# Start of a decoder layer on eight cores: squares of x moved to ScalarE, the halo in two pieces, the first weights in halves, another order of reads and steps

**Profile.** The page is one execution under the profiler, slowest core; times in us unless marked ns, Lnnn a source line. Parts: engine busy times, 40 slices in busy tenths (PEclk is TensorE's granted clock), DMA queues, the critical chain, the costliest instruction groups (busy, mean ns, idle before and its releaser), DMA issues.

```text
span 307.7 us, 5985 instructions; the slowest of 8 cores (304.6 to 307.7 us)
## 1 busy us (share of the span) xinstructions
PE 300.9 (98%) x2383; PEld 290.8 (95%) x2383; DVE 241.8 (79%) x443; ACT 177.4 (58%) x319; POOL 73.9 (24%) x53
## 2 busy tenths in 40 slices
PE   8889999999999999999999999999999999999996
PEld 6789989879999999999999999999999999999996
DVE  1896797898997985999999999999999984444410
ACT  2872875858566764866765765765665643333310
POOL 1700000000000000655645746646644000000000
DMA  6956762243653654466565556555655669776400
GB/s 173 287 198 203 229 185 68 70 136 125 210 179 105 201 206 144 136 207 193 178 207 163 180 182 198 186 178 187 192 172 168 173 165 257 217 210 204 130 19 17
DMA packets 16839, 52.61 MB, mean 171 GB/s; under 512 B 1795, under 2 KB 4140, under 8 KB 16812
## 3 DMA queue, kind: packets, MB, share of 16 engines
q1 hardware_dynamic: 16768, 52.18, 54.8%
q10 hardware_dynamic: 44, 0.05, 0.1%
HBM read 51.16 MB, written 1.06 MB: 170 GB/s over the span
## 4 chain that ended last, share of the span: by engine, by line
PE 88%; DVE 7%; DMA 2%; issue 1%; ACT 0%; SPq 0%; DVEq 0%
PE psum L516 28%; PE psum L518 27%; PE psum L517 27%; DMA x_gains<-x 2%; DVE w_lo L412 2%; DVE u_lo L988 1%; PE psum L649 1%; PE psum L605 1%; PE psum L531 1%; PE psum L626 1%; DVE w_lo L949 1%; DVE scratch L1033 1%; DVE scratch L1043 1%; DVE g_lo L1047 0%; DVE scratch L1025 0%
## 5 line engine op out<-in xcount | busy, mean ns | idle before, releaser
L516 PE MATMUL psum<-u_hi,w_hi 128*128 128x258 f32 (+2 forms) x496 | 145.7, 294 | 2.3 <-DVE w_lo L949 1.3
L518 PE MATMUL psum<-u_hi,w_lo 128*128 128x258 f32 (+2 forms) x496 | 142.1, 287 | 0.0
L517 PE MATMUL psum<-u_lo,w_hi 128*128 128x258 f32 (+2 forms) x496 | 141.7, 286 | 0.0
L747 ACT ACTIVATE w_hi<-w_raw 128x1024 fp32r<-128x1024 f32 (+1 forms) x91 | 93.6, 1034 | 35.6 <-PE psum L518 30.5
L412 POOL TENSOR_TENSOR w_lo<-w_raw,w_hi 128x512 fp32r<-128x512 f32 x40 | 66.1, 1672 | 152.4 <-ACT w_hi L747 152.4
L412 DVE TENSOR_TENSOR w_lo<-w_raw,w_hi 128x1024 fp32r<-128x1024 f32 (+1 forms) x71 | 85.0, 1204 | 21.0 <-ACT w_hi L747 20.9
L516 PEld LDWEIGHTS psum<-u_hi,w_hi 128*128 128x128 f32 x496 | 94.6, 191 | 5.5 <-DVE w_lo L949 1.6
L517 PEld LDWEIGHTS psum<-u_lo,w_hi 128*128 128x128 f32 x496 | 95.2, 192 | 0.4
L518 PEld LDWEIGHTS psum<-u_hi,w_lo 128*128 128x128 f32 x496 | 94.8, 191 | 0.0
L516 PE MATMUL psum<-g_hi,w_hi 128*128 128x256 f32 (+1 forms) x240 | 67.4, 281 | 0.0
L518 PE MATMUL psum<-g_hi,w_lo 128*128 128x256 f32 (+1 forms) x240 | 67.2, 280 | 0.0
(11 more groups left out here) (125 smaller groups left out, 211.9 us busy)
## 6 DMA issues: line engine op xcount, KB each, us to landing
w_raw<-w_main SPq DMA_DIRECT2D x70, 512.0 KB, 4.3
w_raw<-w_down SPq DMA_DIRECT2D x16, 448.0 KB, 4.4
w_raw<-w_down SPq DMA_DIRECT2D x8, 512.0 KB, 4.3
bias<-bias_rows SPq DMA_DIRECT2D x2, 512.0 KB, 6.4
out<-h SPq DMA_DIRECT2D x8, 128.0 KB, 4.3
x_gains<-x SPq DMA_DIRECT2D x3, 260.0 KB, 8.9
x_gains<-x SPq DMA_DIRECT2D x1, 504.0 KB, 10.1
x_gains<-x SPq DMA_DIRECT2D x1, 264.0 KB, 7.1
```

The lines of the kernel that those rows point to most:

```text
L516: pe.matmul(o, hi, a_hi, start=first, stop=False)
L517: pe.matmul(o, hi, a_lo, start=False, stop=False)
L518: return pe.matmul(o, lo, a_hi, start=False, stop=last)
L747: act.activation(w_hi[:, u % SLOTS, 0:n], w_raw[:, u % RAW_SLOTS, 0:n], ACT.Copy).then_inc(w_hi_done, 1)
```

**Old kernel.**

| what | value |
|---|---|
| time, median of 3 runs (lowest to highest) | 308.59 us (308.51 to 308.71) |
| the profiled execution's own time | 309.71 us |
| its span on the slowest core (all cores) | 307.7 us (304.6 to 307.7) |
| busy in the span: PE, DVE, ACT, POOL | 300.9, 241.8, 177.4, 73.9 us |
| busy from 14 to 18 us: PE, DVE, ACT, POOL | 2.56, 4.00, 3.08, 1.97 us |
| busy from 18 to 22 us: PE, DVE, ACT, POOL | 4.00, 4.00, 2.63, 0.00 us |
| DVE busy from 40 to 60, 60 to 80, 80 to 100 us | 17.00, 17.79, 17.35 of 20 us each |
| DMA share and rate from 10 to 14 us | 0.97, 290 GB/s |
| six splits of 512 weight columns on DVE (L949), shortest, median, longest | 673, 678, 2349 ns |
| sum of the squares of x on DVE (L994 to L1001), first to last | 22.07 to 25.48 us |

**Reference program.**

```python
u = rms_norm(h, norm_mix_g[l])                  # x * rsqrt(mean(x * x) + eps) * g
proj = jnp.einsum('bsd,de->bse', u, w_in[l])    # 1024 -> 2304 columns
...                                             # gate_b, gate_c, hc, q, k, v are cut from proj
y_conv = gate_b * causal_dwconv(gate_c * hc, conv_w[l])
...                                             # attention over the last 128 keys, with sinks and bias
h = h + jnp.einsum('bse,ed->bsd', y, w_out[l])
...                                             # rms_norm, w_up, causal_dwconv, silu(g) * val
h = h + jnp.einsum('bsf,fd->bsd', jax.nn.silu(g) * val, w_down[l])
```

**Patch.** The squares of x leave GpSimd: ScalarE makes them, one instruction for each pair of x tiles and one for the halo. The halo was rounded and split tile by tile (eight instructions on ScalarE and eight on VectorE). Now VectorE multiplies it by the gains in two pieces of four tiles, ScalarE rounds each piece and VectorE makes each rest. The first three units of weights are read in halves, each with a semaphore of its own, the first pair of x is read ahead of the first half unit, and x and halves alternate. The steps of the start get places in the list of the first phase. TensorE gets two more warm-up matmuls (`FILL`) ahead of the third k tile of unit 0. The table `MOVED` has other entries, which shift later steps of the first phase too.

```diff
 WARM_UPS = 9
 WARM_AGAIN = 5
+FILL = {2: 2}
...
-BIAS_AFTER = 1
-
 X_STEP = 2
-START_LOADS = (("w", 0), ("x", 0), ("x", 1), ("w", 1), ("x", 2), ("x", 3), ("halo", 0), ("w", 2))
-START_DATA = ((0, 0), 0, 1, (0, 1), 2, 3, (1, 0), (1, 1), 4, 5, 6, 7, 8, 9, 10, 11, (2, 0), 12, 13, 14, 15, (2, 1))
+START_LOADS = (("x", 0), ("half", 0), ("half", 1), ("x", 1), ("half", 2), ("x", 2), ("half", 3), ("x", 3),
+               ("halo", 0), ("half", 4), ("half", 5))
+
+START_HI = (("half_hi", 0), ("x_hi", 0), ("x_hi", 1), ("copy_rows", 0), ("half_hi", 1), ("x_hi", 2), ("x_hi", 3),
+            ("half_hi", 2), ("half_hi", 3), ("x_hi", 4), ("x_hi", 5), ("x_hi", 6), ("x_hi", 7), ("square_x", 0),
+            ("square_x", 1), ("halo_hi", 0), ("half_hi", 4), ("halo_hi", 1), ("half_hi", 5), ("square_x", 2),
+            ("square_x", 3), ("square_halo", 0))
+
+START_REST = (("half_rest", 0), ("x_rest", 0), ("x_rest", 1), ("copy_halo_bias", 0), ("half_rest", 1), ("x_rest", 2),
+              ("x_rest", 3), ("half_rest", 2), ("half_rest", 3), ("x_rest", 4), ("x_rest", 5), ("x_rest", 6),
+              ("x_rest", 7), ("halo_scale", 0), ("halo_scale", 1), ("halo_rest", 0), ("half_rest", 4),
+              ("halo_rest", 1), ("half_rest", 5), ("make_gains", 0))
...
-MOVED = {
...
-}
+MOVED = {
...
+    ("half_hi", 1): 0.25, ("half_hi", 3): 0.25, ("half_rest", 1): 0.25, ("half_rest", 3): 0.25, ("half_rest", 5): 5.4,
...
+    ("square_head", 3): 1.683, ("square_x", 0): -1.15, ("square_x", 2): -0.45, ("square_y", 1): 0.317,
...
+}
...
+    for start in (START_HI, START_REST):
+        steps += [(place * 0.1 - 10, name, n) for place, (name, n) in enumerate(start)]
...
+        halo32 = sb("halo32", [P, KD, HX])
...
+        w_half_loaded = [sem(f"w_half_loaded{u}") for u in range(HALVED)]
...
-                if kind == "w":
-                    load(n)
+                if kind == "half":
+                    u, half = divmod(n, 2)
+                    sp.dma_start(w_raw[:, u, half_columns(half)], w_main[u][:, half_columns(half)]) \
+                      .then_inc(w_loaded[u] if half else w_half_loaded[u], 16)
...
-            for n in range(KD // X_STEP):
-                pool.wait_ge(x_loaded[n], 16)
-                tiles = slice(n * X_STEP, (n + 1) * X_STEP)
-                pool.tensor_tensor(x_square[:, tiles, HX:], x_own[:, tiles, :], x_own[:, tiles, :], ALU.mult) \
-                    .then_inc(x_squared, 1)
-            pool.wait_ge(halo_loaded, 16)
-            pool.tensor_tensor(x_square[:, :, 0:HX], x_halo, x_halo, ALU.mult).then_inc(x_squared, 1)
...
+            def keep_warm(times):
+                for _ in range(times):
+                    pe.matmul(psum[:, STAT_BANK, 0:P], mean_model[:, :], mean_model[:, :], start=True, stop=True)
...
                     if s == 0:
+                        if half == 0 and k in FILL:
+                            keep_warm(FILL[k])
                         pe.wait_ge(x_split, k + 1)
                     if s == T_K:
-                        pe.wait_ge(halo_split, k + 1)
+                        pe.wait_ge(halo_split, 1 + k // (KD // 2))
...
             def half_hi(u, half):
-                act.wait_ge(w_loaded[u], 16)
+                act.wait_ge(w_loaded[u] if half else w_half_loaded[u], 16)
...
             def x_hi(k):
-                if k >= KD:
-                    act.wait_ge(halo_loaded, 16)
-                    k -= KD
-                    act.activation(u_hi[:, k, 0:HX], x_halo[:, k, :], ACT.Copy, scale=x_gains[:, k:k + 1]) \
-                       .then_inc(halo_hi_done, 1)
-                    return
                 act.wait_ge(x_loaded[k // X_STEP], 16)
                 act.activation(u_hi[:, k, HX:], x_own[:, k, :], ACT.Copy, scale=x_gains[:, k:k + 1]) \
                    .then_inc(x_hi_done, 1)
+
+            def halo_hi(half):
+                act.wait_ge(halo_scaled, half + 1)
+                act.activation(u_hi[:, half_tiles(half), 0:HX], halo32[:, half_tiles(half), :], ACT.Copy) \
+                   .then_inc(halo_hi_done, 1)
+
+            def square_x(n):
+                tiles = slice(n * X_STEP, (n + 1) * X_STEP)
+                act.wait_ge(x_loaded[n], 16)
+                act.activation(x_square[:, tiles, HX:], x_own[:, tiles, :], ACT.Square).then_inc(x_squared, 1)
...
-            for data in START_DATA:
-                if isinstance(data, tuple):
-                    half_hi(*data)
-                    continue
-                x_hi(data)
-                if data == BIAS_AFTER:
-                    act.wait_ge(rows_done, 1)
-                    act.activation(rows, psum[0:N_HEADS, PT_BANKS[0], 0:REL], ACT.Copy).then_inc(rows_copied, 1)
-            act.wait_ge(eps_set, 1)
             for name, n in FIRST_PHASE:
                 if name == "weight_hi":
                     weight_hi(n)
+                elif name == "half_hi":
+                    half_hi(n // 2, n % 2)
+                elif name == "x_hi":
+                    x_hi(n)
+                elif name == "halo_hi":
+                    halo_hi(n)
+                elif name == "copy_rows":
+                    act.wait_ge(rows_done, 1)
+                    act.activation(rows, psum[0:N_HEADS, PT_BANKS[0], 0:REL], ACT.Copy).then_inc(rows_copied, 1)
+                elif name == "square_x":
+                    square_x(n)
+                elif name == "square_halo":
+                    act.wait_ge(halo_loaded, 16)
+                    act.activation(x_square[:, :, 0:HX], x_halo, ACT.Square).then_inc(halo_squared, 1)
                 elif name == "mix_root":
+                    act.wait_ge(eps_set, 1)
...
             def split_x(k):
-                if k >= KD:
-                    k -= KD
-                    dve.wait_ge(halo_hi_done, k + 1)
-                    dve.scalar_tensor_tensor(u_lo[:, k, 0:HX], x_halo[:, k, :], x_gains[:, k:k + 1],
-                                             u_hi[:, k, 0:HX].bitcast(F32), ALU.mult, ALU.subtract) \
-                       .then_inc(halo_split, 1)
-                    return
                 dve.wait_ge(x_hi_done, k + 1)
                 dve.scalar_tensor_tensor(u_lo[:, k, HX:], x_own[:, k, :], x_gains[:, k:k + 1],
                                          u_hi[:, k, HX:].bitcast(F32), ALU.mult, ALU.subtract).then_inc(x_split, 1)
 
+            def halo_scale(half):
+                dve.wait_ge(halo_loaded, 16)
+                gains = x_gains[:, half_tiles(half)]
+                each = bass.AP(tensor=gains.tensor, offset=gains.offset, ap=[*gains.ap, [0, HX]])
+                dve.tensor_tensor(halo32[:, half_tiles(half), :], x_halo[:, half_tiles(half), :], each, ALU.mult) \
+                   .then_inc(halo_scaled, 1)
+
+            def halo_rest(half):
+                dve.wait_ge(halo_hi_done, half + 1)
+                dve.tensor_tensor(u_lo[:, half_tiles(half), 0:HX], halo32[:, half_tiles(half), :],
+                                  u_hi[:, half_tiles(half), 0:HX].bitcast(F32), ALU.subtract).then_inc(halo_split, 1)
...
-            for data in START_DATA:
-                if isinstance(data, tuple):
-                    half_rest(*data)
-                    continue
-                split_x(data)
-                if data == BIAS_AFTER:
+            for name, n in FIRST_PHASE:
+                if name == "weight_rest":
+                    unit_rest(n)
+                elif name == "half_rest":
+                    half_rest(n // 2, n % 2)
+                elif name == "x_rest":
+                    split_x(n)
+                elif name == "halo_scale":
+                    halo_scale(n)
+                elif name == "halo_rest":
+                    halo_rest(n)
+                elif name == "copy_halo_bias":
                     dve.wait_ge(rows_done, 1)
                     dve.tensor_copy(halo_bias[:, :, :], psum[:, PT_BANKS[1], 0:2 * HALO_KEYS]
                                     .rearrange("p (e k) -> p e k", e=2)).then_inc(halo_bias_copied, 1)
-            dve.wait_ge(vec_loaded, 16)
-            dve.tensor_scalar(q_gain[:, :], column(V_Q_G), HEAD_DIM ** -0.5, None, ALU.mult)
-            dve.tensor_scalar(neg_sinks[:, :], vec[:, V_SINKS:V_SINKS + N_HEADS + 2], -1.0, None, ALU.mult) \
-               .then_inc(gains_ready, 1)
-            for name, n in FIRST_PHASE:
-                if name == "weight_rest":
-                    unit_rest(n)
+                elif name == "make_gains":
+                    dve.wait_ge(vec_loaded, 16)
+                    dve.tensor_scalar(q_gain[:, :], column(V_Q_G), HEAD_DIM ** -0.5, None, ALU.mult)
+                    dve.tensor_scalar(neg_sinks[:, :], vec[:, V_SINKS:V_SINKS + N_HEADS + 2], -1.0, None, ALU.mult) \
+                       .then_inc(gains_ready, 1)
```

(38 more changed lines are left out.)

**Predicted.** TensorE was taken to bound the kernel almost everywhere, waiting at the start for VectorE, which GpSimd slowed. Gains of 2.4 us (earlier work) and 1.4 us (earlier full clock), less 0.8 us, gave net 3.0 us: 305.6 us, range 304.2 to 307.2.

**Effect.** Run time stayed within half a per cent, down by 0.26%.

| | kernel before | changed kernel |
|---|---|---|
| time, median of 20 runs each | 308.51 us | 307.76 us |
| lowest run | 307.99 us | 307.18 us |
| spans of the eight cores in the profiled execution | 304.6 to 307.7 us | 303.6 to 305.3 us |

The ratio is 0.9974 with a 95% interval of 0.9965 to 0.9983. The kernel is faster by about 0.8 us, where 3.0 us were forecast, and 307.76 us lies above the range of 304.2 to 307.2 us.

A forecast was written before the change was run, and what follows sets the result against it.

The forecast's parts named there:

- VectorE is held by GpSimd at the start: Start: GpSimd's squares slow VectorE's splits; a 260-column x split took 1.0 us beside them, 0.42 us after.
- Squares on ScalarE as the main part: Start: with squares off GpSimd, VectorE is ready for unit 1's first half near 12.5 us; ScalarE's added squares take about 3.5 us.
- Gross gain of 3.8 us: Start: 2.4 us from unit 1 starting earlier and 1.4 us from earlier full clock, before the 0.8 us given back.
- waiting term: Start: TensorE waits less for VectorE, so unit 1 starts near 14.2 us instead of 16.57 us, 2.4 us earlier.
- clock term: Start: without pauses TensorE reaches 2.4 GHz earlier; up to 16 passes save 0.09 us each, 1.4 us.
- Early full clock: Start: passes quicken from 0.21 to 0.12 us by 14 to 16 us instead of near 20 us, saving 1.4 us.
- 0.8 us lost at unit 3 and in the rearranged attention: Unit 3 near 23 us and attention: ScalarE's added squares bring VectorE to its limit, giving back 0.8 us.
- Net 3.0 us: Whole kernel: gross gain of 3.8 us less 0.8 us given back, for a time of 305.6 us.

**Why the prediction had the right sign and a gain four times too large.**

The main cause of the measured outcome: the start gained 2.9 us by the time the MLP began, and 1.65 us of it were given back because a new 4032-byte buffer moved all tensors allocated behind it, among them the u and g tensors that TensorE reads in the MLP. The stretch of the up-projection (first to last scaled tile) went from 121.2 to 122.0 us and that of the down-projection (first to last output sum) from 53.4 to 54.25 us. With that buffer allocated last the changed kernel took 305.58 us, ratio 0.989 (0.986 to 0.992) to the kernel before, where as it stood it took 307.76 us, ratio 0.9974.

- **VectorE is held by GpSimd at the start: right.** The prediction read this from x splits of 1.0 us beside the squares and 0.42 us after them. With the squares on ScalarE, in the slowest core, the eight x splits took 487 ns in the mean in place of 820, and the six weight splits 686 in place of 958. Put back on GpSimd in the changed kernel, the squares brought 913 ns for the x splits, unit 3 (the value tile of the input projection) at 25.3 us in place of 22.9, and 309.94 us. The weight splits stayed at 686 ns there: which splits are held depends on which lie beside a square. The Trainium skill says in "SBUF — State Buffer", "Who interferes with whom", that a VectorE instruction with two SBUF inputs contends with a GpSimd instruction that reads SBUF. The trace agrees: splits read two SBUF tensors, the squares read SBUF, and two splits took 2.48 us beside a halo square of 2.42 us.
- **Squares on ScalarE as the main part: right, but not alone.** In the kernel before, the squares alone moved the first scaled tile of the up-projection from 120.25 to 118.75 us, 1.5 of the 2.9 us, and the time to 306.69 us, ratio 0.9936 (0.9914 to 0.9957). In the changed kernel they are worth 2.3 us (119.65 against 117.35), and the rest of the change without them 0.6 us. So the two parts are worth more together than the sum of each alone by some 0.8 us at most; each mark is from one execution, and copies of one program differ by up to 0.5 us. That VectorE, freed of GpSimd, waits for what the reads bring, and gets it sooner when the weights are read in halves, would explain this, but was not tried by itself.
- **Gross gain of 3.8 us: too large for the median core, by its waiting term.** The prediction added 2.4 us of earlier work to 1.4 us of earlier full clock, from the slowest core, where passes of 0.21 us lasted to near 20 us. Unit 3 began there at 27.1 us, but at 25.3 us in the median core. Slowest against slowest (27.1 and 23.7 us) the gain is 3.4 us, median against median 2.4.

  The clock term held in the median core too. Six of the eight cores of the kernel before ran their warm-up matmuls behind the bias at the full rate (ten instructions in 1.38 us, against 2.50 us in the other two), but five of these six lost it again after waits: between 11 and 20 us their granted clock is 0.50 for a time, which is the level of 1.2 GHz, and 13 to 24 of their passes came 0.21 us apart. The median over all eight cores is 14 such passes, at 0.09 us each an estimate of 1.3 us; in the changed kernel no core fell, and the median is none.

  What was too large is the wait: from 7 us to unit 3 TensorE waited 3.1 us in the median core before and 1.8 us after, 1.3 us less in place of 2.4, for it now waits for unit 2, in the slowest core for 1.46 us, held by the halo's transfer. One of the five cores of the kernel before (us; PE busy; granted clock; DMA share; GB/s), whose waits of 0.71 and 0.84 us ended at 10.63 and 12.49 us:

```profile
10.00:12.00 2.00, 1.02 (x6) 1.00 0.98 280
12.00:14.00 2.00, 1.51 (x8) 0.74 0.88 274
14.00:16.00 2.00, 1.09 (x6) 0.50 1.06 335
16.00:18.00 2.00, 1.93 (x9) 0.50 0.97 335
18.00:20.00 2.00, 2.00 (x12) 0.56 0.57 229
20.00:22.00 2.00, 2.00 (x15) 1.00 0.38 66
```

- **Early full clock: right, and a little earlier than said.** In a core of the changed kernel that still runs its ten warm-up instructions in 2.50 us, passes of 258 columns went from 0.21 us apart to 0.12 between 13.2 and 13.6 us, that is from 1.2 to 2.4 GHz, where 14 to 16 us were expected. The profile's granted clock says 1.00 at both rates in a core that has not yet had the full rate, so there the rate is read from the spacing of the passes. The rows of that core:

```profile
8.53 2.50 PE L534 MATMUL psum<-mean_model 128*128 128x128 f32 x10
...
13.19 0.42 PE L529 MATMUL psum<-u_lo,w_hi 128*128 128x258 f32 x1
13.41 0.34 PE L530 MATMUL psum<-u_hi,w_lo 128*128 128x258 f32 x1
13.59 0.29 PE L528 MATMUL psum<-u_hi,w_hi 128*128 128x258 f32 x1
13.71 0.28 PE L529 MATMUL psum<-u_lo,w_hi 128*128 128x258 f32 x1
```

- **0.8 us lost at unit 3 and in the rearranged attention: wrong.** No loss is seen there. The lead was 2.4 us at unit 3 and 2.9 us at the first output tile, 71.5 us from the one to the other in the kernel before and 70.95 us in the changed one. The two copies of the kernel before with only an unused buffer took 71.0 and 70.9 us, so a real growth of the lead by 0.5 us is not shown either. The order of the attention's steps was not tried by itself.
- **"Net 3.0 us": the step that failed.** The sum ended with the first phase and put the rest, the MLP's passes, at no change without a reason. A lead of 2.9 us was there at 117 us, near the net of 3.0 partly by luck: the gross gain at unit 3 was 1.4 us too large and the 0.8 us of loss did not come. The diff's one line for a new buffer has a price in every later pass: 0.8 ns in each pass of the up-projection and 1.8 ns in each of the down-projection, 0.8 and 0.85 us in all. The kernel before with nothing but the same 4032 bytes unused took 310.39 us, ratio 1.0061 (1.004 to 1.0082), and showed the same two lengths. With the buffer allocated last, the changed kernel had 121.2 and 53.4 us again and took 305.58 us, the forecast time of 305.6 us but not by the forecast terms. No operation stood for this in the diff, and it could not be seen in a view of waits.

The stage times here are medians of the eight cores in one profiled execution of each kernel. By them the changed kernel should be 1.25 us faster (2.9 - 1.65); by the times of 20 runs, each that of its slowest core, it is 0.75 us. This half microsecond is not explained. It is no larger than the scatter of the starts: the profiled execution of the kernel before took 309.71 us, 1.2 us over its median, and that of the changed kernel 307.36 us, 0.4 us under its own.

**What to carry to other kernels.**

Compare stage by stage against the trace before, the stages that were not touched too: a stretch of full engines that is 0.7% longer shows no wait, and is seen only as a length that agrees in all cores. Allocate a new buffer behind the others. Where it has to go ahead of them, time the shift as a change of its own: here 64 and 4032 bytes cost 2.25 and 1.65 us of stretches, and 4096 bytes nothing. And check a sum read from the slowest core against the median core: its waits and its clock at the start are traits of that core in that execution.

**What the runs showed of the hardware.**

- TensorE's rate at full clock depends on where tensors lie in a partition. With the weights and x in place, and the u and g tensors and all buffers behind them moved by 0, 64, 4032 and 4096 bytes, the up-projection took 121.2, 121.7, 122.0 and 121.15 us and the down-projection 53.4, 55.15, 54.25 and 53.35 us. The eight output tiles ahead of them, which read other parts of the g tensors for y and the attention, showed nothing (17.2 to 17.3 us from first to last in all). The likely reading, that it is the place of TensorE's own operands, is not shown, as the buffers of the other engines moved with them. The period, which tensor matters and whether a still better place exists were not tried.
- Whether a core has the full clock early differs from execution to execution. Ten warm-up instructions at 7 to 9 us took 1.38 us in some cores and 2.50 us in others of the same program; in the profiled execution of the changed kernel three cores had 2.50. There TensorE had been busy since 0.99 us, and stayed at 1.2 GHz to 13 us; why is open. The Trainium skill, in "TensorE: Matmul & The Clock Gate", "What's actually happening", describes a gate that looks at activity in free-running windows; that equal programs start at different rates agrees with it.
- After short waits at the start a core can lose the full clock again. In the profiled execution of the kernel before, five of eight cores had it at 7 to 8 us and then showed a granted clock of 0.50 for a time between 11 and 20 us, with passes at 0.21 us in place of 0.12, after TensorE had waited two to four times for VectorE's splits, 0.2 to 1.4 us each. One core with three such waits of 1.0 to 1.4 us kept it. Counting the copies with an unused buffer, 12 of 24 cores of the kernel before fell in this way, and 0 of 24 cores of the changed kernel, which waited less.
- Of a square on GpSimd and a split on VectorE that lie beside each other, the later one seems to be held. Beside the halo's square an x split took up to 2.1 us in place of 0.48 in the kernel before. With the squares back on GpSimd in the changed kernel, a weight split that began together with that square (14.09 and 14.08 us) took its usual 0.68 us, the square took 2.42 us in place of 1.98, and the two x splits behind it took 2.48 us. It is one case, and the times of GpSimd in a profile are rough.
